# The bias of the merge gates as a one-row product on TensorE, and the gates' tanh straight from PSUM

## Chip, cores and metric

The kernel runs on all 8 cores of one Trainium2 chip. Each core computes 128 of the 1024 tokens, with no exchange between cores. The time is device microseconds of the slowest core. The profiler's record gives a span for each core, from its first to its last instruction, and the TensorE clock granted to it (1.00 is 2.4 GHz, 0.50 is 1.2 GHz).

## What is computed

One layer of a decoder trunk with three mixers side by side and a gated feed-forward network (D = 1024, f32):

```
h = rms_norm(x, norm_mix) * (1 + sc1) + sh1
u = h @ w_in                                    # split among the mixers
y_conv = conformer_conv(...)                    # GLU, 31 taps, LayerNorm, silu, @ conv_w_out
y_nsa  = nsa_mixer(...)                         # 8 heads: compressed, selected, window
y_lru  = rglru_block(...)                       # conv of 4, gated scan, @ lru_w_out
gm_conv, gm_nsa, gm_lru = split(sigmoid(h @ w_merge + b_merge), 3)
merged = gm_conv * y_conv + gm_nsa * y_nsa + gm_lru * y_lru
x = x + g1 * (merged @ w_out)
h2 = rms_norm(x, norm_ffn) * (1 + sc2) + sh2
a, b = split(h2 @ w_ffn_in, 2)
x = x + g2 * ((silu(a) * b) @ w_ffn_out)
out = rms_norm(x, final_norm)
```

The change touches the line of the merge gates: three gates of 1024 columns, for 128 tokens on the core, with a bias of 1024 values each.

## The kernel before

Every engine has its own instruction list, written out by hand, and engines wait for each other on semaphores that count.

Weights come in units of 512 KB (128 partitions of 1024 f32), in the order of the list UNITS, into a ring of 9 buffers (RAWU), to which the FFN adds four (RAWX). SyncE (SP) issues all of these loads in program order. A unit is loaded once the unit that was in its buffer has been used (slot_free, L311); w_mm counts the units that TensorE has used, and unit_used(name) (L307) gives the count to wait for. Units from fi00 on wait for out_nsa11 when their buffer is a new one.

After the projections comes the attention stage, eight steps u = 0 to 7, one for each head. In step u TensorE does scores(u + 1) into banks 0 to 3 (L1106 in fp32r with 64 rows, L1107 a small product), transposes of the exponentials of head u (turn_p, L1115, four groups), and values (L1127, 64 columns each). VectorE does maxima(u + 1) (L1628), ScalarE exps(u + 1) (L756) and the copies of transposed tiles out of PSUM (turned_p, L765). exps(u + 1) stands on ScalarE behind turned_p(u, 3).

Between these TensorE has filling work, FILL (L399). In steps 0 to 5 it is half a merge gate: (lru, 0), (lru, 1), (conv, 0), (conv, 1), (nsa, 0), (nsa, 1), 512 columns each, in four quarters of one unit (whole_two, L1060; the instruction is recorded at L1066; two f32 products, four instructions to a quarter). The first quarter follows scores(u + 1), the others stand between the transposes and the values. In step 0 the first two quarters stand ahead of scores(0) and the third ahead of scores(1). In steps 6 and 7 the filling work is the output products of lru and conv. All of it goes to bank 7. fill_used says that VectorE has emptied the bank.

VectorE empties a gate (used, L1668): it adds the bias BM, 128 partitions by 1024 columns, to bank 7 into GM (L1679). Its order in a step is: maxima(u + 1), taps of the convolution or other work, weights(u), rows of the modulation (mod_row, L1329, each a load of 512 KB into one of three buffers MP), used(gate), small_used, outputs(u), one or two rows more. small_used (steps 4 and 5) subtracts the LayerNorm's mean (L1691) or takes its variance; scores(6) and scores(7) wait for it (L1102), since the sums lie in a bank of scores.

ScalarE takes the tanh of a whole gate of 1024 columns in place, GM to GM (L775), at the ends of steps 2, 4 and 7. GM is used by add_branch (L1654) in steps 6 and 7 and after them; the sigmoid is made from the tanh as (tanh + 1), with the halves elsewhere.

The bias is loaded three times by load_b_merge (L461), one row of 4 KB spread over 128 partitions: once ahead of the gates' units, and after the loads of steps 1 and 3. The second and third wait for the last sum with the bias before them. In each step SP issues two rows of the modulation, two units, further rows, two units. A row waits until VectorE has used the row three before it.

Of the kernel before, what the change touches and what calls it, by code (L numbers as in the profile page):

```python
# [18 lines left out]
F32 = mybir.dt.float32  # L19
F32R = mybir.dt.float32r  # L20
ALU = mybir.AluOpType
ACT = mybir.ActivationFunctionType

NCORES = 8
P = 128
S = 1024
D = 1024
KT = D // P
NB = S // P
OWN = S - P  # L30
HW = 512
# [30 lines left out]
BRANCH = ("lru", "conv", "nsa")  # L62
# [69 lines left out]
def build(nc):  # L132
    def dram(name, shape, kind="ExternalInput"):
        return nc.dram_tensor(name, shape, F32, kind=kind).ap()
# [8 lines left out]
    bmerge_d = dram("b_merge", [3, D])  # L143
# [6 lines left out]
    with ctx:  # L150
        def at(name, shape, dt, kb):
            return nc.alloc_sbuf_tensor_at(name, shape, dt, offset=16512 + int(kb * KB))
# [4 lines left out]
        PS = ctx.enter_context(nc.psum_tensor("PS", [P, 8, HW], F32))  # L157
# [42 lines left out]

        OWNH = at("OWNH", [P, KT, NCV], F32, 116)
        OWN_ROWS = OWNH[:, :, HALO:NCV]
        BM = at("BM", [P, D], F32, 58.5)

        PB = at("PB", [P, 2, 1728], F32, 0)
        PT = at("PT", [P, 2, 4, P], F32, 13.5)
# [9 lines left out]
        GM = at("GM", [P, 3, D], F32, 22.5)  # L216
# [36 lines left out]
        ONES = at("ONES", [P, P], F32, CO + 3.625)  # L253
# [33 lines left out]
        s = {n: sem(n) for n in names}  # L287
# [19 lines left out]
        def unit_used(name):  # L307

            return s["w_mm"], PE_USED[AT[name]]
# [79 lines left out]
        for u in range(NST):  # L389
# [3 lines left out]
            if u % 2 == 0 and u:  # L393
# [5 lines left out]
        FILL = [[("gate", "lru", 0)], [("gate", "lru", 1)], [("gate", "conv", 0)], [("gate", "conv", 1)],  # L399
                [("gate", "nsa", 0)], [("gate", "nsa", 1)],  # L400
                [("out", "lru", 0), ("out", "lru", 1)], [("out", "conv", 0), ("out", "conv", 1)]]
        FILL_AT = {}
# [2 lines left out]
                FILL_AT[job] = len(FILL_AT)  # L405


        SMALL = {4: [("sum",)], 5: [("var",)]}
        SMALL_AT = {job: n for n, u in enumerate(SMALL) for job in SMALL[u]}
        SMALL_COL = {job: 3 * HW + P * (2 + i) for u in SMALL for i, job in enumerate(SMALL[u])}  # L410

# [12 lines left out]
        def _(sp):  # L424
# [36 lines left out]
            def load_b_merge(n):  # L461

                if n:
                    sp.wait_ge(s["fill_used"], FILL_AT["gate", BRANCH[n - 1], 1] + 1)
                else:
                    sp.wait_ge(*unit_used("vw"))
                    sp.wait_ge(s["own_ready"], 1)
                sp.dma_start(BM[:], bmerge_d[n].partition_broadcast(P)).then_inc(s["bm_loaded"], 16)

            for b in range(2):  # L470
                for i in range(HALF):
# [80 lines left out]
        def _(act):  # L552
# [206 lines left out]
            def turned_p(u, k):  # L759
                n = min(4, len(TILES) - 4 * k)  # L760
                q = NG * u + k
                if q >= 2:
                    act.wait_ge(s["att_pg"], q - 1)
                act.wait_ge(s["att_tg"], TI[u, k] + 1)
                act.activation(PT[:, q % 2, 0:n, :].rearrange("p a b -> p (a b)"),  # L765
                               PS[:, 4 + TI[u, k] % 2, 0:n * P], ACT.Copy).then_inc(s["att_ev"], 1)
# [2 lines left out]
                act.wait_ge(s["att_tg"], OI[u] + 1)  # L769
                act.activation(YN[:, u // 2, :], PS[:, 4 + OI[u] % 2, 0:P], ACT.Copy).then_inc(s["att_ev"], 1)  # L770

            def merge_gate(n):

                act.wait_ge(s["fill_used"], FILL_AT["gate", BRANCH[n], 1] + 1)
                act.activation(GM[:, n, :], GM[:, n, :], ACT.Tanh, scale=0.5).then_inc(s["gm_ready"], 1)  # L775


            MERGE_GATE_AT = (2, 4, 7)
            exps(0)
            for u in range(NST):  # L780

                turned_p(u, 0)
                turned_p(u, 1)
                if u == 5:
                    act.wait_ge(s["small_used"], SMALL_AT["sum",] + 1)
                    act.wait_ge(s["merged_step"], 1)
                    act.activation(CSQ[:], CACC[:], ACT.Square).then_inc(s["ln_sq"], 1)
                if u == 6:
                    act.wait_ge(s["ln_rec"], 1)
                    act.activation(RS[:], RS[:], ACT.Sqrt).then_inc(s["ln_rstd"], 1)  # L790
                turned_p(u, 2)
                turned_p(u, 3)
                if u < NST - 1:
                    exps(u + 1)
                if u - 1 in OI:
                    turned_o(u - 1)
                if u == 6:
                    act.wait_ge(s["ln_norm"], CC)
                    act.activation(CSQ[:], CACC[:], ACT.Tanh).then_inc(s["ln_tanh"], 1)
                if u in MERGE_GATE_AT:  # L800
                    merge_gate(MERGE_GATE_AT.index(u))
            act.wait_ge(s["g1_mm"], 1)
            act.activation(G1B[:], PS[:, 2:4, :], ACT.Copy, scale=0.5).then_inc(s["g1_ready"], 1)
            turned_o(NST - 1)
# [60 lines left out]
        def _(pe):  # L865
# [191 lines left out]
                parts = [(halves(f"{name}{i}", 2), (2 * i, 2 * i + 1), every) for i in QK]  # L1057
                rows(out, parts, ha, hb, 6 * n, 6 * n + 6).then_inc(s["w_mm"], 1)

            def whole_two(out, name, h, n, nk):  # L1060

                wait_raw(pe, f"{name}{n}")
                w = raw(f"{name}{n}").rearrange("p (k n) -> p k n", k=2)
                for i in range(2):
                    k = 2 * n + i
                    last = pe.matmul(out, h[:, k, :], w[:, i, :], start=(k == 0), stop=(k == nk - 1))  # L1066
                last.then_inc(s["w_mm"], 1)

            pe.wait_ge(s["own_ready"], 1)
# [4 lines left out]
            for n in QK:  # L1074
                whole_two(PS[:, 2, :], "q", OWN_ROWS, n, KT)
                if n == 1:
                    pe.wait_ge(s["lg_out"], 1)
                    pe.wait_ge(s["g_out"], 2)
                    for j in range(CC):
                        last = pe.transpose(PS[:, 4, j * P:(j + 1) * P], LGTOK[:, j * P:(j + 1) * P], IDENT[:])  # L1080
                    last.then_inc(s["lgt_mm"], 1)
            pe.wait_ge(s["wg_loaded"], 16)
            for k in range(KT):
                last = pe.matmul(PS[:, 3, 0:3 * HEADS], OWN_ROWS[:, k, :], WG[:, k, :], start=(k == 0), stop=(k == KT - 1))
# [3 lines left out]
            for j in range(GROUP):  # L1088
                last = pe.transpose(PS[:, 1, j * P:(j + 1) * P], QTOK[:, j * P:(j + 1) * P], IDENT[:])
            last.then_inc(s["qt_mm"], 1)  # L1090

            def scores(u):
# [3 lines left out]
                if u:  # L1096
                    pe.wait_ge(s["att_mx"], u)
                if u - 2 in SMALL:
                    pe.wait_ge(s["small_used"], SMALL_AT[SMALL[u - 2][0]] + 1)

# [40 lines left out]
            def fill(job, part):  # L1141

                kind = job[0]
                if part == 0:
                    if FILL_AT[job]:
                        pe.wait_ge(s["fill_used"], FILL_AT[job])
                    else:
                        pe.wait_ge(s["cv_ready"], 2)
                if kind == "gate":
                    whole_two(PS[:, 7, :], f"gate_{job[1]}{job[2]}", OWN_ROWS, part, KT)  # L1150
                    return
                if kind == "out":
                    pe.wait_ge(s["y_full" if job[1] == "lru" else "ln_silu"], 1)
                    out_products(PS[:, 7, :], *job[1:])
                    return

            def small(u):
                pe.wait_ge(s["att_mx"], u + 2)
                for job in SMALL[u]:
                    kind, a = job[0], SMALL_COL[job]  # L1160
# [25 lines left out]
            for u in range(NST):  # L1186
                jobs = FILL[u]
                gate = jobs[0][0] == "gate"
# [11 lines left out]
                for k in range(NG):  # L1200
                    if k == NG - 1 and u in SMALL:
                        small(u)
# [15 lines left out]
            spread(1, 0, "g2_mm")  # L1218

            pe.wait_ge(s["att_oo"], NST)  # L1220
            pe.wait_ge(s["fill_used"], len(FILL_AT))
            pe.wait_ge(s["att_ev"], OI[NST - 1] + 1)
            for h in range(2):
                out_products(PS[:, 6 + h, :], "nsa", h)
# [19 lines left out]
            for k in range(KT):  # L1244
                if k % 4 == 0:
                    pe.wait_ge(s["xn_ready"], k // 4 + 1)
                last = pe.transpose(PS[:, 4 + k // 4, (k % 4) * P:(k % 4 + 1) * P], XN2[:, k * P:(k + 1) * P], IDENT[:])
# [48 lines left out]
        def _(dve):  # L1296
# [357 lines left out]
            def add_branch(n, h, ps, signal=None):  # L1654

                cs = slice(h * HW, (h + 1) * HW)
                dve.wait_ge(s["gm_ready"], n + 1)
                if n == 0:
                    merged.link(dve.scalar_tensor_tensor(MERGED[:, cs], GM[:, n, cs], 1.0, ps, ALU.add, ALU.mult))
                    if signal:  # L1660
                        dve.sem_inc(s[signal], 1)
                    return
                merged.link(dve.scalar_tensor_tensor(TMP[:], GM[:, n, cs], 1.0, ps, ALU.add, ALU.mult))
                if signal:
                    dve.sem_inc(s[signal], 1)
                merged.link(dve.tensor_tensor(MERGED[:, cs], MERGED[:, cs], TMP[:], ALU.add))

            def used(job):  # L1668

                kind = job[0]  # L1670
                if kind == "gate":
                    dve.wait_ge(*unit_used(f"gate_{job[1]}{job[2]}3"))
                else:
                    dve.wait_ge(*unit_used(f"out_{job[1]}{job[2]}1"))
                if kind == "gate":
                    n, h = BRANCH.index(job[1]), job[2]
                    cs = slice(h * HW, (h + 1) * HW)
                    dve.wait_ge(s["bm_loaded"], 16 * (n + 1))
                    dve.tensor_tensor(GM[:, n, cs], PS[:, 7, :], BM[:, cs], ALU.add).then_inc(s["fill_used"], 1)  # L1679
                if kind == "out":  # L1680
                    add_branch(BRANCH.index(job[1]), job[2], PS[:, 7, :], "fill_used")

# [54 lines left out]
            for h in range(2):  # L1737
                cs = slice(h * HW, (h + 1) * HW)
# [7 lines left out]
            for h in range(2):  # L1746
                cs = slice(h * HW, (h + 1) * HW)
# [32 lines left out]
            for h in range(2):  # L1780
                cs = slice(h * HW, (h + 1) * HW)
# [8 lines left out]
            for h in range(2):  # L1790
                cs = slice(h * HW, (h + 1) * HW)
# [107 lines left out]
```

## Time and profile before

| | us |
|---|---|
| the two times of the kernel before | 489.78 and 512.79, median 501.29 |
| the profiled execution | 487.95 |
| span of its slowest core, core 0 | 486.2 |
| spans of the other cores | 475.7 to 483.5 |

| engine, core 0 | busy us | share of the span |
|---|---|---|
| TensorE | 426.9 | 88% |
| VectorE | 349.0 | 72% |
| ScalarE | 223.1 | 46% |

The time of the profiled execution is longer than the span of its slowest core by what lies around it. Busy shares are means over stages with different limits: the attention stage is about 120 us long, the FFN stage behind it a little more. TensorE's ends are modelled, so a gap between starts is the surer measure of one instruction. In the rows below PE is TensorE, DVE VectorE, ACT ScalarE, SPq SyncE's queue.

### The profile page before, as it was taken

To read this page: it belongs to the slowest core of one execution; us is meant where nothing else is said; L and a number is where in the kernel's file an instruction comes from. 1 tells how busy PE (TensorE), PEld (TensorE's weight loads), DVE (VectorE), ACT (ScalarE), POOL (GpSimd) and SP (SyncE) were. 2 spreads that over 40 slices of the span, in tenths; PEclk is the share of its full clock that TensorE was granted. 3 is DMA by queue.
4 is the path that set the end of the run, shared out by engine and by line. 5 is a ranking of instruction groups with operands and counts; after the bars stand their busy time and mean duration, and the time that the engine had idled before them with its cause. 6 is when DMAs were issued, how large, how long until landed. Compare 5 with 4: busy or idle time off the path is not lost.

```text
span 486.2 us, 5498 instructions; the slowest of 8 cores (475.7 to 486.2 us)
## 1 busy us (share of the span) xinstructions
PE 426.9 (88%) x1931; PEld 318.8 (66%) x1931; DVE 349.0 (72%) x647; ACT 223.1 (46%) x332; POOL 6.5 (1%) x24
## 2 busy tenths in 40 slices
PE   0656999999998579999999997999996999999884
PEld 0545888877786378656766676576543788887663
DVE  4879995575399905898987765583436689987765
ACT  2367352202463517433334323335224988777672
POOL 5000000000000000000000000000000000000000
PEclk9978899999998869999999997899999799999998
DMA  7999730417311922999479789747599499999961
GB/s 221 339 290 325 212 122 30 143 44 172 131 43 55 259 53 70 287 356 338 170 217 302 282 226 322 270 173 253 164 286 395 119 330 328 340 330 319 332 248 43
DMA packets 34571, 108.65 MB, mean 223 GB/s; under 512 B 7536, under 2 KB 8432, under 8 KB 34544
## 3 DMA queue, kind: packets, MB, share of 16 engines
q1 hardware_dynamic: 30384, 107.28, 67.0%
q10 hardware_dynamic: 4160, 1.03, 1.7%
q8 instruction: 15, 0.25, 0.2%
q14 instruction: 12, 0.10, 0.1%
HBM read 106.74 MB, written 0.52 MB: 221 GB/s over the span
## 4 chain that ended last, share of the span: by engine, by line
PE 71%; DMA 15%; DVE 6%; issue 3%; ACT 3%; SPq 1%; DVEq 0%; ACTq 0%
PE PS L1066 17%; PE PS L935 11%; PE PS L892 10%; PE PS L1049 9%; DMA RAWU<-units 8%; PE PS L1127 5%; PE PS L1106 5%; PE PS L1281 4%; DMA X<-x 3%; PE PS L1115 3%; PE PS L958 2%; DMA WM<-mod 2%; DMA ST<-ST 2%; PE PS L970 1%; SPq L445 1%
## 5 line engine op out<-in xcount | busy, mean ns | idle before, releaser
L1066 PE MATMUL PS<-RAWU,OWNH 128*128 128x512 f32 x128 | 62.3, 618 | 1.0 <-DMA RAWU<-units 1.0
L765 ACT ACTIVATE PT<-PS 128x512 f32<-128x512 f32 (+1 forms) x32 | 16.6, 542 | 71.0 <-PE PS L1115 71.0
L349 DVE TENSOR_TENSOR LOU<-RAWU,HIU 128x1024 fp32r<-128x1024 f32 x37 | 44.5, 1220 | 3.7 <-ACT HIU L343 3.5
L343 ACT ACTIVATE HIU<-RAWU 128x1024 fp32r<-128x1024 f32 x37 | 38.3, 1055 | 6.6 <-DMA RAWU<-units 6.2
L1329 DVE CUSTOM_DVE_ANT_0 MP<-MP,CROW,COLS 128x1024 f32<-128x1024 f32 x24 | 30.2, 1281 | 10.2 <-DMA MP<-mod_rest 10.0
L1066 PEld LDWEIGHTS PS<-RAWU,OWNH 128*128 128x128 f32 x128 | 23.2, 198 | 21.3 <-issue 18.8
L1520 DVE SCALAR_TENSOR_TENSOR CACC<-CVI,COLS,CACC 128x128 f32<-128x128 f32 x120 | 32.3, 346 | 0.0
L884 PE MATMUL PS<-IDENT,X 128*128 128x128 f32 x64 | 12.6, 369 | 22.5 <-DVE X L1316 22.5
L1127 PEld LDWEIGHTS PS<-V,PT 128*128 128x128 f32 x208 | 26.5, 192 | 8.7 <-issue 7.7
L892 PE MATMUL PS<-HH,HIU 128*128 128x512 f32 x64 | 27.0, 421 | 3.9 <-DVE HL L1361 3.8
L1127 PE MATMUL PS<-V,PT 128*128 128x64 f32 x208 | 26.2, 269 | 0.6 <-ACT PT L765 0.6
L892 PE MATMUL PS<-HH,LOU 128*128 128x512 f32 x64 | 26.5, 414 | 0.0
L884 PEld LDWEIGHTS PS<-IDENT,X 128*128 128x128 f32 x64 | 10.7, 193 | 24.1 <-issue 14.7
L892 PE MATMUL PS<-HL,HIU 128*128 128x512 f32 x64 | 26.2, 409 | 0.0
L349 DVE TENSOR_TENSOR LOX<-RAWX,HIU 128x1024 fp32r<-128x1024 f32 x15 | 18.2, 1221 | 10.3 <-ACT HIU L343 10.3
L349 DVE TENSOR_TENSOR LOU<-RAWU,HIX 128x1024 fp32r<-128x1024 f32 x18 | 21.6, 1220 | 3.6 <-ACT HIX L343 3.5
L935 PE MATMUL PS<-HH,HIU 128*128 128x512 f32 (+1 forms) x96 | 23.8, 392 | 0.0
L1329 DVE CUSTOM_DVE_ANT_0 WM<-WM,CROW,COLS 128x1024 f32<-128x1024 f32 x16 | 20.2, 1278 | 2.8 <-DMA WM<-mod 2.8
L1049 PE MATMUL PS<-HIU,H2H 128*128 128x512 f32 x52 | 21.1, 406 | 1.0 <-issue 1.0
L1049 PE MATMUL PS<-LOU,H2H 128*128 128x512 f32 x56 | 21.8, 390 | 0.0
L935 PE MATMUL PS<-HH,LOU 128*128 128x512 f32 (+1 forms) x96 | 21.2, 363 | 0.0
L935 PE MATMUL PS<-HL,HIU 128*128 128x512 f32 (+1 forms) x96 | 21.1, 362 | 0.0
(255 smaller groups left out, 933.2 us busy)
## 6 DMA issues: line engine op xcount, KB each, us to landing
RAWU<-units SPq DMA_DIRECT2D x119, 512.0 KB, 8.9
MP<-mod_rest SPq DMA_DIRECT2D x24, 512.0 KB, 7.4
RAWX<-units SPq DMA_DIRECT2D x21, 512.0 KB, 9.4
WM<-mod SPq DMA_DIRECT2D x16, 512.0 KB, 11.3
X<-x SPq DMA_DIRECT2D x8, 512.0 KB, 13.3
RAWU<-mod_rest SPq DMA_DIRECT2D x8, 512.0 KB, 5.6
BM<-b_merge SPq DMA_DIRECT2D x3, 512.0 KB, 6.5
ST<-ST ACTq DMA_DIRECT2D x4, 252.0 KB, 8.6
```

The source lines that it names most:

```text
L343: act.activation(high_half(name), raw(name), ACT.Copy).then_inc(s["w_hi"], 1)
L349: dve.tensor_tensor(low_half(name), raw(name), high_half(name).bitcast(F32), ALU.subtract).then_inc(s["w_lo"], 1)
L884: last = pe.transpose(out, X[:, i, k * P:(k + 1) * P], IDENT[:])
L892: ins = pe.matmul(PS[:, c + 4 * half, :], w[:, k % 2, c * P:(c + 1) * P], h[:, k, positions(half)], start=(k == 0 and n == 0), stop=(k == ...
L935: last = pe.matmul(out, w[:, k, :], h[:, k, a:a + n], start=(i == 0), stop=(i == 3 * KT - 1))
L1049: last = pe.matmul(out, h[:, k, :], w[:, i, cols], start=(n == 0), stop=(n == len(terms) - 1))
L1066: last = pe.matmul(out, h[:, k, :], w[:, i, :], start=(k == 0), stop=(k == nk - 1))
L1106: pe.matmul(flat[:, cols], x, y[r, cols], start=(n == 0), stop=(n == 2))
L1127: last = pe.matmul(PS[:, 6, br * HD:(br + 1) * HD], PT[0:m, (NG * u + k) % 2, n - 4 * k, :], v, start=(n == 0 or TILES[n - 1][0] != br), s ...
L1281: last = pe.matmul(PS[:, 6 + h, :], y[:, i % 2, f, :], w[:, 0, h * HW:(h + 1) * HW], start=(i == 0 and f == 0 and n == 0), stop=(i == NF - ...
L1329: return dve.tensor_tensor_reduce(w, w, CROW[:], 1.0, bias, ALU.mult, ALU.add, out)
L1520: ins = dve.scalar_tensor_tensor(CACC[:, c, :], src, w, CACC[:, c, :], ALU.mult, ALU.add)
```

## The change

The bias becomes a product: ONES (one row of 128) as the weights, one row of 512 bias values as the moving operand, into bank 7, as the first of the gate's accumulation. BM has one partition, and its load is 4 KB. VectorE's sum goes. ScalarE takes the tanh from bank 7 into GM, half a gate at a time, once TensorE has done the gate's last quarter, and ahead of exps(u + 1). TensorE waits for gm_ready, which counts halves now, before it fills bank 7 again. The second and third bias loads wait for TensorE's first quarter of the half before.

```diff
-        BM = at("BM", [P, D], F32, 58.5)
+        BM = at("BM", [1, D], F32, 58.5)
...
+        NGATE = sum(job[0] == "gate" for job in FILL_AT)
...
                 if n:
-                    sp.wait_ge(s["fill_used"], FILL_AT["gate", BRANCH[n - 1], 1] + 1)
+                    sp.wait_ge(*unit_used(f"gate_{BRANCH[n - 1]}10"))
...
-                sp.dma_start(BM[:], bmerge_d[n].partition_broadcast(P)).then_inc(s["bm_loaded"], 16)
+                sp.dma_start(BM[:], bmerge_d[n].unsqueeze(0)).then_inc(s["bm_loaded"], 16)
...
-            def merge_gate(n):
-
-                act.wait_ge(s["fill_used"], FILL_AT["gate", BRANCH[n], 1] + 1)
-                act.activation(GM[:, n, :], GM[:, n, :], ACT.Tanh, scale=0.5).then_inc(s["gm_ready"], 1)
-
-
-            MERGE_GATE_AT = (2, 4, 7)
+            def merge_gate(job):
+
+                n, h = BRANCH.index(job[1]), job[2]
+                act.wait_ge(*unit_used(f"gate_{job[1]}{h}3"))
+                act.activation(GM[:, n, h * HW:(h + 1) * HW], PS[:, 7, :], ACT.Tanh, scale=0.5).then_inc(s["gm_ready"], 1)
+
...
                 turned_p(u, 2)
                 turned_p(u, 3)
+                if FILL[u][0][0] == "gate":
+                    merge_gate(FILL[u][0])
                 if u < NST - 1:
                     exps(u + 1)
...
-                if u in MERGE_GATE_AT:
-                    merge_gate(MERGE_GATE_AT.index(u))
...
-            def whole_two(out, name, h, n, nk):
+            def whole_two(out, name, h, n, nk, biased=False):
...
-                    last = pe.matmul(out, h[:, k, :], w[:, i, :], start=(k == 0), stop=(k == nk - 1))
+                    last = pe.matmul(out, h[:, k, :], w[:, i, :], start=(k == 0 and not biased), stop=(k == nk - 1))
...
                 if part == 0:
-                    if FILL_AT[job]:
-                        pe.wait_ge(s["fill_used"], FILL_AT[job])
+                    if kind == "gate" and FILL_AT[job]:
+                        pe.wait_ge(s["gm_ready"], FILL_AT[job])
+                    elif kind == "gate":
+                        pe.wait_ge(s["cv_ready"], 2)
+                    elif FILL_AT[job] > NGATE:
+                        pe.wait_ge(s["fill_used"], FILL_AT[job] - NGATE)
                     else:
-                        pe.wait_ge(s["cv_ready"], 2)
+                        pe.wait_ge(s["gm_ready"], NGATE)
                 if kind == "gate":
-                    whole_two(PS[:, 7, :], f"gate_{job[1]}{job[2]}", OWN_ROWS, part, KT)
+                    if part == 0:
+                        pe.wait_ge(s["bm_loaded"], 16 * (BRANCH.index(job[1]) + 1))
+                        pe.matmul(PS[:, 7, :], ONES[0:1, :], BM[:, job[2] * HW:(job[2] + 1) * HW], start=True, stop=False)
+                    whole_two(PS[:, 7, :], f"gate_{job[1]}{job[2]}", OWN_ROWS, part, KT, biased=True)
                     return
...
-                dve.wait_ge(s["gm_ready"], n + 1)
+                dve.wait_ge(s["gm_ready"], 2 * n + h + 1)
...
-                if kind == "gate":
-                    n, h = BRANCH.index(job[1]), job[2]
-                    cs = slice(h * HW, (h + 1) * HW)
-                    dve.wait_ge(s["bm_loaded"], 16 * (n + 1))
-                    dve.tensor_tensor(GM[:, n, cs], PS[:, 7, :], BM[:, cs], ALU.add).then_inc(s["fill_used"], 1)
```

## Rows read from the trace of the kernel before

**Rows 1.** List of cores: span, mean granted TensorE clock.

```profile
core 0: 486.2 us, clock 0.946
core 1: 476.3 us, clock 0.956
core 2: 481.4 us, clock 0.958
...
core 7: 483.5 us, clock 0.961
```

**Rows 2.** Timeline of TensorE, cores 0 and 1: start, duration; the transposes of MERGED.

```profile
357.82 0.66 PE L1232 MATMUL PS<-IDENT,MERGED 128*128 128x128 f32 x4 [1.13 <-DVE MERGED L1666]
...
346.15 0.66 PE L1232 MATMUL PS<-IDENT,MERGED 128*128 128x128 f32 x4 [1.12 <-DVE MERGED L1666]
```

**Rows 3.** Chain of core 1 in order of time: start, duration, what.

```profile
291.07 2.60 PE PS L1106 x12
...
293.89 1.92 PE PS L1066 x4
...
296.68 1.72 PE PS L1066 x4
...
438.83 13.63 DMA RAWU<-units
```

**Rows 4.** Waits of TensorE, 222 to 345 us, cores 0 and 1: total, times, longest.

```profile
PE PS L1106 <- issue: 2.4, 1, 2.4
...
PE PS L1066 <- DVE GM L1679: 0.5, 1, 0.5
```

**Rows 5.** Timeline of VectorE on core 0 in step 4; idle time before in brackets.

```profile
295.83 1.28 DVE L1329 CUSTOM_DVE_ANT_0 MP<-MP,CROW,COLS 128x1024 f32<-128x1024 f32 x1 [5.25 <-DMA MP<-mod_rest]
...
297.04 0.69 DVE L1679 TENSOR_TENSOR GM<-PS,BM 128x512 f32<-128x512 f32 x1
297.64 0.68 DVE L1691 SCALAR_TENSOR_TENSOR CACC<-PS,CACC 128x512 f32<-128x512 f32 x1
```

**Rows 6.** Timeline of TensorE: end of scores(5) and scores(7), core 0, core 1.

```profile
282.80 0.38 PE L1107 MATMUL PS<-KC,QS 64*128 64x63 f32 x2
...
320.59 0.38 PE L1107 MATMUL PS<-KC,QS 64*128 64x63 f32 x2
...
277.73 0.38 PE L1107 MATMUL PS<-KC,QS 64*128 64x63 f32 x2
...
308.91 0.38 PE L1107 MATMUL PS<-KC,QS 64*128 64x63 f32 x2
```

**Rows 7.** SP's queue and slices of 1 us, core 0; last columns DMA share, GB/s.

```profile
280.07 0.33 SPq L468 DMA_DIRECT2D BM<-b_merge  x1
...
283.00:284.00 1.00, 1.00 (x4) 0.53 (x4) 0.67 (x1) 0.00 (x0) 0.00 (x0) 1.00 0.80 143
...
295.00:296.00 1.00, 1.00 (x8) 0.72 (x6) 0.17 (x1) 0.00 (x0) 0.00 (x0) 1.00 1.21 410
```

**Rows 8.** Stretches of core 0 (first) and core 2: PE, PEld, DVE, ACT, POOL, PEclk.

```profile
296.00:318.00 22.00, 19.57 (x81) 13.43 (x80) 14.27 (x30) 6.07 (x13) 0.00 (x0) 0.77 0.81 286
...
224.00:237.00 13.00, 13.00 (x73) 10.74 (x72) 12.79 (x43) 5.94 (x16) 0.00 (x0) 0.87 0.42 145
296.00:318.00 22.00, 22.00 (x110) 16.90 (x109) 17.71 (x45) 8.24 (x16) 0.00 (x0) 0.84 0.85 275
```

**Rows 9.** Timeline of core 0, step 1, TensorE and ScalarE; last, a gate's tanh.

```profile
248.55 1.88 PE L1066 MATMUL PS<-RAWU,OWNH 128*128 128x512 f32 x4
256.05 1.04 PE L1115 MATMUL PS<-IDENT,PB 128*128 128x128 f32 x8
...
249.09 1.14 ACT L756 ACTIVATE PB<-PB,SM 128x1024 f32<-128x1024 f32 x1
...
251.28 0.19 ACT L756 ACTIVATION_READ_ACCUMULATOR PB<-PB,SM 128x1 f32 x1
...
266.48 1.05 ACT L775 ACTIVATE GM<-GM 128x1024 f32<-128x1024 f32 x1
```

More of the change, by code:

```diff
@@ L1220, in _ @@
             pe.wait_ge(s["att_oo"], NST)
-            pe.wait_ge(s["fill_used"], len(FILL_AT))
+            pe.wait_ge(s["fill_used"], len(FILL_AT) - NGATE)
             pe.wait_ge(s["att_ev"], OI[NST - 1] + 1)
@@ L1670, in used @@
                 kind = job[0]
-                if kind == "gate":
-                    dve.wait_ge(*unit_used(f"gate_{job[1]}{job[2]}3"))
-                else:
+                if kind == "out":
                     dve.wait_ge(*unit_used(f"out_{job[1]}{job[2]}1"))
-                if kind == "gate":
-                    n, h = BRANCH.index(job[1]), job[2]
-                    cs = slice(h * HW, (h + 1) * HW)
-                    dve.wait_ge(s["bm_loaded"], 16 * (n + 1))
-                    dve.tensor_tensor(GM[:, n, cs], PS[:, 7, :], BM[:, cs], ALU.add).then_inc(s["fill_used"], 1)
                 if kind == "out":
```

## The prediction

> **What bounds the kernel now.** I read the list of cores first. The slowest, core 0, spans 486.2 us, core 7 483.5, core 2 481.4, core 1 476.3 [rows 1]. The profiled execution took 487.95, so 1.75 us lie outside the span of its slowest core.
>
> Next I asked what ties a core's span to the attention stage, in which every edit of this change lies (L1143 to L1225, L773, L1668). Its end is marked by the transposes of MERGED: the second group starts at 357.82 us on core 0 and at 346.15 on core 1 [rows 2]. Taken from the spans that leaves 128.4 and 130.2 us. What follows is thus nearly of one length on each core. The reason is in the code: the 66 FFN units may be loaded only once out_nsa11 is used, and the chain's longest piece late in core 1 is a wait of 13.63 us for these units [rows 3]. A microsecond won or lost in the attention stage therefore arrives at the end as one.
>
> Then the chain inside the stage. On core 1 it is TensorE piece after piece: scores, a quarter of a gate product, transposes, values [rows 3]. The waits of TensorE on core 1 between 222 and 345 us are a few tenths each; one is for VectorE's sum with the bias, 0.5 us [rows 4]. So for most cores TensorE alone bounds the stage, and VectorE and ScalarE have room. Core 0 shows one exception, a stop of 2.4 us before scores [rows 4].
>
> **That stop.** At 295.83 us VectorE starts a modulation row for which it had waited 5.25 us, then adds the bias (0.69), then subtracts the layer norm's mean (0.68, L1691), which ends at about 298.3 [rows 5]. Scores of the step after next wait for that (small_used, L1102), and start at 298.48. The granted clock from 296 to 318 us is 0.77 on core 0, the halved level for the first part of it [rows 8]. From the small product of step 5's scores to that of step 7's, core 0 takes 320.59 - 282.80 = 37.79 us, core 1 308.91 - 277.73 = 31.18 [rows 6]. The whole stop with its slow clock costs 6.6 us. Core 7 has one of the same kind.
>
> **Why the row was late, and what the change does to it.** SP's queue puts the bias load at 280.07 us, ahead of the two rows of that step: it had waited for the gate's sum on VectorE. While it runs, the DMA engines are 0.80 busy but move 143 GB/s; in the slice from 295 us, with unit and row loads alone, it is 410 [rows 7]. So 128 copies of one 4 KB row seem to move slowly. After the change the same place issues 4 KB and waits for TensorE's first quarter of the gate instead (unit gate_..10), long past by then. The rows and units behind it come up to 2.5 us sooner, and 512 KB are out of their way (at 410 to 143 GB/s 1.3 to 3.7 us). VectorE also drops 0.69 us between the late row and the mean. The mean on core 0 had to be about 2.3 us earlier for no stop at all. The sum of these is 4.5 to 6.9 us minus what the unit wait (the third row is queued behind a unit that waits for TensorE) keeps, so I count the stop as gone: -6.6 us on core 0, about as much on core 7, nothing on the other six. Their own late rows are only waited for by VectorE.
>
> **What is added.** Six products of one row by 512 columns, f32, each at the head of a gate. No such product is in this trace. The nearest is the f32 product of 128 rows by 512 columns: two instructions, and four take 1.72 us [rows 3], so 0.86 each. From above: 0.86 plus the passage between shapes. Four gate instructions that follow the 64-row scores take 1.92 instead of 1.72 [rows 3], 0.20 for one change of shape; with the one-row product the way goes from 64 rows over one to 128, one change more, and two more for the first gate, which follows 128-row work: 7 x 0.20 = 1.4. From below: an instruction of the scores, 64 rows and 512 columns in the fp32r form, takes some 0.23 us (12 of them, three narrow, in 2.60 [rows 3]); were the one-row product as quick, twelve cost 2.7. A negative price is excluded, since an instruction is added to a full engine. I take 6 x 0.86 + 1.4 = 6.6 us, since the type, which sets the two instructions, is that of the gate product, and keep 2.7 for the range. All of it is on the path of every core: the first stands between q's transposes and the first scores, the others ahead of a quarter that TensorE starts without a wait.
>
> The Trainium skill speaks here against the change: TensorEngine Tiling, Key Properties, says that switching the tiling mode, not just the tile, drains the engine. The 0.20 us behind the scores agrees. By the rule the sum is the 6.6 above, without it 5.2.
>
> **What is removed or moved.** VectorE loses 6 x 0.69 us [rows 5], all in time in which it waits for TensorE or rows: nothing beyond the stop above (on core 1 also the 0.5 us wait [rows 4]). ScalarE gets six tanh of 512 columns, about 0.6 each, for three of 1.05 [rows 9]. They now stand ahead of the next step's exponentials, waiting for the gate's last quarter, and what queues behind is exactly these exponentials. On core 0 in step 1: the last quarter runs from 248.55 to about 250.4, the tanh ends at about 251.0, exponentials, which took from 249.09 to 251.47, end at about 253.4; TensorE transposes them at 256.05 [rows 9]. 2.6 us of cover stay, plus the product's 0.86, so it costs nothing; without cover each step would lose what it is late by. The next gate waits for this tanh too (gm_ready); it starts one quarter (1.9 us) ahead of those transposes, some 3 us after the tanh: nothing. Tanh after exponentials loads no table in the present trace. The first bias load was not waited for and still isn't.
>
> **Sum.** Core 0: 486.2 - 6.6 + 6.6 = 486.2. Core 7: 483.5. Core 2, which has no stop: 481.4 + 6.6 = 488.0. The slowest becomes core 2 (its span of 481.4 [rows 1] is the third), and the time 488.0 + 1.75 = 489.8 us, 0.4% above the profiled one. The two times shown for before, 489.78 and 512.79, lie 23 us apart with their median midway; my sum is made for executions like the profiled one, to which the lower is near. A difference under 2% (10 us) a measurement of this kernel can't tell from none.
>
> **Rivals.**
> Stop stays (0.17). The third row of step 4 also sits behind a unit that waits for TensorE, which no edit frees; if some core still stops there, or at another late row, it pays both: 486.2 + 6.6 + 1.75 = 494.6. For it: all cores wait for rows in that step. Against: only two crossed the line, and these by 2.4 us.
> Clock falls in the gates (0.12), the slower side. The granted clock falls to half also without a stop: core 2 has TensorE busy throughout 296 to 318 and 0.84 granted, and 0.87 in 224 to 237 [rows 8]; losses of 3.5 and 1.7 us. Both stretches hold scores, transposes and 64-column values with few gate products. The change puts a one-row product between scores and gate, lengthening just such a stretch in five steps which now run at full clock. It decides beyond +2%, that is 8 us over my forecast: five falls of 1.7 on one core, 489.8 + 8.5 = 498.3. Against: the next gate quarter follows at once, and no step with a gate lost clock except after a stop.
> Product cheap (0.13). Twelve instructions at 0.23, or several of them overlapped: core 2 481.4 + 2.7, time 485.8. For it: one row of weights. Against: time there has followed columns and type.
> Others (0.06): exponentials late after all in a step with less cover, about 491 to 495; or the freed DMA time helps elsewhere, below 480.
> My forecast has 0.52, with 487 to 492 as its own range: 5.2 instead of 6.6 for the products, and core 2 with one fall of the clock more.
>
> **How the numbers follow.** 489.8 is the likeliest case. The range takes in the cheap product, with core 2's first fall absent (485.8 - 1.7 = 484.1), and above the stop and nearly all of the clock case, to 498.5. Faster by 2% would need 478: 0.04. Slower by 2% is over 497.7: part of the clock case and mishaps, 0.13. The rest 0.83.
>
> **What would show it.** TensorE with 12 one-row instructions of 0.43 us, gates 1.0 us longer from scores to scores; the span from the last transposes to the end still 128 to 131; no idle before scores of step 6 on any core and clock 1.00 there; exponentials ended before their transposes; rows of step 4 landed 3 us earlier relative to scores. I am wrong if the slowest core is one with a stop, if the granted clock of steps 1 to 5 is below 1, or if the cores without a stop don't grow by 5 to 7 us.

## The result and the profile after

The changed kernel is slower: ratio to before 1.021 (95% interval 1.0151 to 1.0268), some 10 us; whether the loss reaches 2% the interval leaves open. The median of 12 runs is 505.04 us (497.43 to 558.21), of 10 runs of before 491.47. Some executions, of before too, have a stage of some cores, mostly the FFN, at a granted clock of 0.81; the ratios leave out those that this makes longest (nearly all of e1 to e4), and of the profiled execution of the changed kernel (503.31 us), where it holds for the FFN stage of cores 6 and 7, I read the spans of cores 0 to 5 alone. The list of cores, to be set beside [rows 1]:

```profile
core 0: 497.7 us, clock 0.934
core 1: 493.3 us, clock 0.938
...
core 3: 489.7 us, clock 0.947
...
core 7: 501.6 us, clock 0.898
```

Core 1, which had no stop before, grew from 476.3 to 493.3 us. The transposes of MERGED say where, core 1's timeline again (L1239 is L1232 of before):

```profile
362.46 0.66 PE L1239 MATMUL PS<-IDENT,MERGED 128*128 128x128 f32 x4 [1.13 <-DVE MERGED L1673]
```

They start 16.3 us later than in [rows 2], and 130.8 us remain to the end, against 130.2. The loss lies ahead of the mark, and what comes behind it passes it on.

TensorE's timeline of core 1 shows what it is: first the gate of step 1, then that of step 2. L1107 ends the scores, L1156 is the new product, L1066 the gate's first quarter, L1115 the transposes behind it.

```profile
237.43 0.38 PE L1107 MATMUL PS<-KC,QS 64*128 64x63 f32 x2
237.74 1.12 PE L1156 MATMUL PS<-BM,ONES 1*128 1x512 f32 x2
238.79 1.98 PE L1066 MATMUL PS<-RAWU,OWNH 128*128 128x512 f32 x4
240.61 1.04 PE L1115 MATMUL PS<-IDENT,PB 128*128 128x128 f32 x8
...
252.63 0.38 PE L1107 MATMUL PS<-KC,QS 64*128 64x63 f32 x2
252.94 1.12 PE L1156 MATMUL PS<-BM,ONES 1*128 1x512 f32 x2
254.00 3.42 PE L1066 MATMUL PS<-RAWU,OWNH 128*128 128x512 f32 x4
257.21 1.33 PE L1115 MATMUL PS<-IDENT,PB 128*128 128x128 f32 x8
```

From the product's start to the quarter's start are 1.05 us. But the gate's first quarter takes 257.21 - 254.00 = 3.21 us in step 2, where it took 240.61 - 238.79 = 1.82 in step 1. Slices of 1 us of core 1 give the reason in their clock column, the third from the right (PE busy is the second value):

```profile
252.00:253.00 1.00, 1.00 (x9) 0.84 (x7) 0.74 (x2) 0.05 (x1) 0.00 (x0) 1.00 1.00 410
...
255.00:256.00 1.00, 1.00 (x2) 0.34 (x1) 0.97 (x8) 0.00 (x0) 0.00 (x0) 0.50 0.00 0
...
258.00:259.00 1.00, 1.00 (x7) 0.76 (x6) 0.93 (x6) 0.80 (x2) 0.00 (x0) 1.00 0.57 111
```

The granted clock drops to 1.2 GHz while TensorE is busy without a gap, right behind scores and one-row product, and is back at 2.4 GHz within 4 us. This step is 1.7 us longer by it. In the last of several slow steps, and in one that stands alone, the clock stays low for longer (nearly 7 us in step 5 of core 1), and the step is 3.3 us longer. On each of the eight cores, two to five of the five first quarters behind scores(2) to scores(6) are slow in this way, 27 of 40, and a core's slow steps add up to 6.6 to 10.1 us. Before, three of the 40 were slow, all three behind scores(6) and a wait of TensorE ahead of them: on cores 0 and 7 the stop, and on core 5 a wait of only 0.21 us:

```profile
293.02 0.46 PE L1106 MATMUL PS<-KH,QH 64*128 64x512 f32 x1 [0.21 <-issue]
...
295.76 3.60 PE L1066 MATMUL PS<-RAWU,OWNH 128*128 128x512 f32 x4
```

The rest went mostly as meant. TensorE waited for nothing that was added, and no core stopped before scores(6). Its waits on core 1, 205 to 350 us:

```profile
PE PS L1127 <- ACT PT L766: 0.6, 2, 0.3
PE PS L1106 <- DVE SM L1637: 0.6, 1, 0.6
```

The exponentials, behind the tanh on ScalarE's timeline of core 1, end at 252.05, and their transposes start at 257.21; 1.4 us of that cover come from the slow quarter:

```profile
249.19 0.60 ACT L777 ACTIVATE GM<-PS 128x512 f32<-128x512 f32 x1 [1.27 <-PE PS L1066]
249.68 1.14 ACT L757 ACTIVATE PB<-PB,SM 128x1024 f32<-128x1024 f32 x1
...
251.86 0.19 ACT L757 ACTIVATION_READ_ACCUMULATOR PB<-PB,SM 128x1 f32 x1
```

On VectorE of core 0, which had the stop of 2.4 us before, a row of step 4 is still waited for 6.21 us, but the mean behind it waits for TensorE's sum (L1174) now, and not TensorE for it:

```profile
302.31 1.28 DVE L1336 CUSTOM_DVE_ANT_0 MP<-MP,CROW,COLS 128x1024 f32<-128x1024 f32 x1 [6.21 <-DMA MP<-mod_rest]
...
305.49 0.69 DVE L1691 SCALAR_TENSOR_TENSOR CACC<-PS,CACC 128x512 f32<-128x512 f32 x1 [1.89 <-PE PS L1174]
```

The row starts 12.1 us behind the last product of scores(5), where it was 13.0 before ([rows 5] against [rows 6]): only 1 us sooner. That core 0 no longer stops it thus owes in part to TensorE, which comes to scores(6) 2.7 us later than at full clock and without the product. What the smaller loads do alone is seen in e11 below.

### The profile page after: what moved, and what is told of

The parts are those of the page before. It is cut to its first block, busy times and chain, and to the rows that moved or that the text cites. A ratio compares the mean times of both kernels' runs of the same rounds, so it can differ in the third digit from the quotient of the medians.

```text
span 501.6 us, 5513 instructions; the slowest of 8 cores (489.7 to 501.6 us)
## 1 busy us (share of the span) xinstructions
PE 450.5 (90%) x1943; PEld 331.9 (66%) x1943; DVE 343.9 (69%) x641; ACT 220.8 (44%) x335; POOL 6.5 (1%) x24
## 4 chain that ended last, share of the span: by engine, by line
PE 84%; DMA 6%; DVE 5%; ACT 2%; issue 2%; SPq 0%; DVEq 0%; ACTq 0%
PE PS L1066 20%; PE PS L1049 14%; PE PS L935 10%; PE PS L892 10%; PE PS L1288 6%; PE PS L1127 5%; PE PS L1106 4%; PE PS L993 3%; PE PS L1115 3%; DMA X<-x 3%; PE PS L958 2%; DMA WM<-mod 2%; DMA ST<-ST 1%; PE PS L1156 1%; PE PS L970 1%
## 5 line engine op out<-in xcount | busy, mean ns | idle before, releaser
L1066 PE MATMUL PS<-RAWU,OWNH 128*128 128x512 f32 x128 | 68.4, 672 | 0.0
L1066 PEld LDWEIGHTS PS<-RAWU,OWNH 128*128 128x128 f32 x128 | 24.5, 207 | 26.9 <-issue 26.8
L884 PE MATMUL PS<-IDENT,X 128*128 128x128 f32 x64 | 10.8, 328 | 23.2 <-DVE X L1323 23.2
L884 PEld LDWEIGHTS PS<-IDENT,X 128*128 128x128 f32 x64 | 9.2, 171 | 24.5 <-issue 14.4
L1049 PE MATMUL PS<-HIU,H2H 128*128 128x512 f32 x52 | 23.6, 454 | 1.0 <-issue 1.0
L1049 PE MATMUL PS<-LOU,H2H 128*128 128x512 f32 x56 | 24.2, 433 | 0.0
L1049 PE MATMUL PS<-HIU,H2L 128*128 128x512 f32 x52 | 23.3, 448 | 0.0
L757 ACT ACTIVATE PB<-PB,SM 128x1024 f32<-128x1024 f32 (+2 forms) x24 | 18.3, 765 | 8.6 <-DVE SM L1637 8.6
```

What stands on the lines that cost most here:

```text
L884: last = pe.transpose(out, X[:, i, k * P:(k + 1) * P], IDENT[:])
L1049: last = pe.matmul(out, h[:, k, :], w[:, i, cols], start=(n == 0), stop=(n == len(terms) - 1))
L1066: last = pe.matmul(out, h[:, k, :], w[:, i, :], start=(k == 0 and not biased), stop=(k == nk - 1))
```

## The experiments

A measure that looks at the attention stage alone is the time from the last product of scores(0) to that of scores(7), from start to start as in [rows 6], taken on each core. The third column has the last five of its seven intervals, from scores(2) to scores(7), where no clock falls; each holds one gate product, and the expectations call them steps 2 to 6. The fourth column counts the gates' first quarters in these intervals that took over 2.1 us from start to start, on eight cores in one execution of each kernel; the others took 1.7 to 1.8.

| kernel | product at a gate | scores(2) to (7), five intervals, us | slow first quarters, of 40 | scores(0) to (7), us: all cores, median | ratio, 95% interval |
|---|---|---|---|---|---|
| before | none | 14.1 14.7 14.1 15.8 15.4 | 3 | 89.3 to 96.9, 90.5 | 1 |
| changed | 1 row, head | 15.2 15.8 15.2 16.8 16.4 | 27 | 100.5 to 104.0, 102.3 | 1.021 (1.015 to 1.027) |
| e8, the same | 1 row, head | as above | 24 | 100.5 to 104.0, 100.6 | 1.017 (1.009 to 1.026) |
| e3, e10: before plus | 1 row, head | as above | 25 and 26 | 99.4 to 106.2, 102.2 and 102.0 | 1.024 (1.020 to 1.029) |
| e1, e12 | 1 row, inside | 15.4 16.0 15.4 17.0 16.6 | 5 and 2 | 94.9 to 98.3, 96.5 and 95.7 | 1.006 (1.003 to 1.009) |
| e7 | 64 rows, head | 15.0 15.3 15.0 16.3 16.3 | 2 | 92.4 to 95.8, 92.5 | 1.005 (1.001 to 1.009) |
| e2, e9 | 128 rows, head | 15.0 15.6 15.0 16.6 16.2 | 3 and 0 | 92.9 to 94.7, 94.6 and 93.0 | 1.005 (1.001 to 1.009) |
| e5 | 128 rows, fp32r | 14.4 15.0 14.4 16.0 15.6 | 1 | 89.8 to 91.5, 90.7 | 0.998 (0.993 to 1.003) |
| e4, e11 | none | 14.1 14.7 14.1 15.8 15.4 | 1 and 1 | 88.7 to 90.4, 89.5 and 88.7 | 0.993 (0.989 to 0.997) |
| e6: before, other loads | none | 14.1 14.7 14.1 15.8 15.4 | 3 | 89.4 to 91.0, 90.5 | 0.995 (0.990 to 0.999) |

The ratios are those of e8, e10, e12, e7, e9, e5, e11 and e6; e1 to e4 have none and give only their attention stage. In step 0 a fall of the clock that costs 1.7 us stands on one to six of the cores of every kernel, before too (four); it comes without the change as well.

**Where the product stands (e1, e12).** It goes to the middle of the gate's second quarter, between two 128-row products.

```diff
+                    if i and between:
+                        between()
-                    last = pe.matmul(out, h[:, k, :], w[:, i, :], start=(k == 0 and not biased), stop=(k == nk - 1))
+                    last = pe.matmul(out, h[:, k, :], w[:, i, :], start=(k == 0), stop=(k == nk - 1))
```

Expected:

> The changed kernel with the bias product moved from the head of a gate into the middle of its second quarter, so that it stands between two 128-row products of 512 columns and no longer behind the scores; the load of the next bias waits for that quarter. Theory A (the product's own time is small, 1.05 us each, and the rest of the loss is the clock that falls behind scores plus one-row product): the first quarter of each gate takes 1.9 us again, the granted clock of steps 1 to 5 is 1.00 on cores at full power, four or five falls of 1.7 us are saved, and the time is 6 to 9 us under that of the changed kernel: ratio to before 1.00 to 1.008. Theory B (the added time and the waits on gm_ready cost the 10 us, whatever the place): ratio stays at 1.02.

> The one-row product in the middle of the second quarter once more, for a time at full clock in the FFN stage. Its steps were 15.4, 16.0, 15.4, 17.0 and 16.6 us: 1.24 us a product, no fall in most. 7.4 us on the cores without a stop, less what the stop gave on the slowest: ratio 1.003 to 1.011.

TensorE on core 1 of e12, step 2; L1068 is the gate, L1158 the product, L1129 the values:

```profile
251.80 1.02 PE L1068 MATMUL PS<-RAWU,OWNH 128*128 128x512 f32 x2
252.76 1.12 PE L1158 MATMUL PS<-BM,ONES 1*128 1x512 f32 x2
253.81 1.13 PE L1068 MATMUL PS<-RAWU,OWNH 128*128 128x512 f32 x2
254.77 1.00 PE L1129 MATMUL PS<-V,PT 128*128 128x64 f32 x8
```

No first quarter of this core is slow. On all cores two of 40 are, both on core 0, behind scores(4) and scores(6), and five in e1. The product costs more time by itself, 1.24 us a step instead of 1.05, since both neighbours are now of another shape (0.96 instead of 0.86 us for each half of the quarter), yet the stage is 5 to 6 us shorter than the changed kernel's.

**How many rows it has (e2, e9, e7).** The same place and columns, with zeros in the further rows.

```diff
-        BM = at("BM", [1, D], F32, 58.5)
+        BM = at("BM", [P, D], F32, 58.5)
...
-                        pe.matmul(PS[:, 7, :], ONES[0:1, :], BM[:, job[2] * HW:(job[2] + 1) * HW], start=True, stop=False)
+                        pe.matmul(PS[:, 7, :], ONES[:], BM[:, job[2] * HW:(job[2] + 1) * HW], start=True, stop=False)
```

(e7 has ONES[0:64, :] and BM[0:64, ...].) Expected:

> The changed kernel with the bias product at the same place and of the same length, but over 128 rows: the bias tile has 128 partitions, zero outside the first. Theory A1 (what counts is how few rows of the array the product uses): the clock no longer falls in steps 2 to 5, ratio 1.00 to 1.01. Theory A2 (what counts is that any further 0.9 to 1.1 us stand between scores and gate, or where in time the gate falls): the falls stay, ratio about 1.02. The product itself should take 0.86 to 1.05 us in both.

> The product over 128 rows at the head once more, for a time at full clock in the FFN stage, which its first run did not give. Its steps were 15.0, 15.6, 15.0, 16.6 and 16.2 us, six products of 0.86, no falls behind them; six times 0.86 is 5.2 us on the cores without a stop before, whose place among the slowest the cores with the stop lose: ratio 1.000 to 1.006.

> The changed kernel with the bias product over 64 rows at the head of a gate, the shape class of the scores that precede it; other rows than the first zero. If few rows of the array count as little work for the clock, this lies between: product 0.86 to 1.0 us, falls in some of the steps 2 to 5 (one to three on a core); with falls as often as with one row, it is not the rows that count but the change to a third shape; with none, 64 rows are enough.

Step 2 of e9 (core 2: L1157, gate L1067, transposes L1116), then of e7 (core 0):

```profile
251.27 1.12 PE L1157 MATMUL PS<-BM,ONES 128*128 128x512 f32 x2
252.24 1.88 PE L1067 MATMUL PS<-RAWU,OWNH 128*128 128x512 f32 x4
253.95 1.04 PE L1116 MATMUL PS<-IDENT,PB 128*128 128x128 f32 x8
```

```profile
253.59 0.66 PE L1157 MATMUL PS<-BM,ONES 64*128 64x512 f32 x1
253.61 0.38 PE L1108 MATMUL PS<-KC,QS 64*128 64x63 f32 x2
254.09 0.59 PE L1157 MATMUL PS<-BM,ONES 64*128 64x512 f32 x1
254.61 1.98 PE L1067 MATMUL PS<-RAWU,OWNH 128*128 128x512 f32 x4
256.43 1.04 PE L1116 MATMUL PS<-IDENT,PB 128*128 128x128 f32 x8
```

With 128 rows there is nothing to pay but some 0.9 us an interval, and with 64 rows 0.5 to 0.9; the lower figure is that of intervals like the one shown, in which the first of its two instructions starts beside the last small product of the scores (L1108). The gate's first quarter takes 1.7 to 1.8 us in nearly all intervals. I had expected one to three falls a core with 64 rows in steps 2 to 5; there were none, but in step 6 two cores lost 3.3 us each, the clock falling already in the product. In e2 three cores lost 1.7 us each in one interval, in e9 none. So what makes the clock fall in 24 to 27 of 40 quarters is neither the added time nor its place in time: it is the product of one row behind scores of 64. The few falls that the other kernels have come without such a product too (e4, e6, e11), and what decides on them is open. What lies between 1 and 64 rows wasn't tried.

**The product alone (e3, e10).** Before, with a one-row product at each gate's head whose values the gate overwrites; bias, sum, loads and tanh as before.

```diff
+                    if part == 0:
+                        pe.matmul(PS[:, 7, :].rearrange("p (a b) -> p a b", a=4), ONES[0:1, :], OWN_ROWS[0:1, 0:4, :], start=True, stop=True)
                     whole_two(PS[:, 7, :], f"gate_{job[1]}{job[2]}", OWN_ROWS, part, KT)
```

> The kernel before with nothing changed but a one-row product of 512 columns at the head of each gate, whose values are overwritten by the gate's own start. Theory A: it brings the falls of the clock by itself, and keeps the stop before scores(6) on one or two cores or hides it in the falls: ratio 1.02 to 1.03, as the whole change or a little worse. Theory B (the new place of the tanh and the waits for it cause the loss): ratio at most 1.013, six products of 1.05 us.

> The kernel before plus a one-row product at the head of each gate once more, for a time at full clock in the FFN stage. Its steps were those of the changed kernel; so the ratio should be the changed kernel's, 1.015 to 1.027. If the changed kernel's other edits cost time too, this one lies under it by as much.

Step 4 of e10, core 0:

```profile
290.99 1.12 PE L1151 MATMUL PS<-OWNH,ONES 1*128 1x512 f32 x2
292.04 3.68 PE L1066 MATMUL PS<-RAWU,OWNH 128*128 128x512 f32 x4
```

It gives the whole loss, 1.024. It also has no stop before scores(6), though its loads are those of before. The late row, the one of step 4 that VectorE waits for last ahead of the mean, starts 9.8 to 12.0 us behind scores(5), where it was 9.6 to 13.0 before, and the interval to scores(6) is 1 to 3 us longer on TensorE; that this gives the row time enough is my reading.

**All but the product (e4, e11).** The changed kernel with the line of the product taken out; the bias is left out of the gates.

> The changed kernel without the bias product (the bias is left out of the gates); everything else stays: 4 KB loads, tanh from PSUM, the waits. Theory A: steps 1 to 5 at full clock, no stop before scores(6), the slowest core 3 to 7 us faster than before: ratio 0.985 to 0.995. Theory B: the tanh ahead of the exponentials and gm_ready cost time, ratio over 1.00.

> The changed kernel without the product (the bias is left out of the gates) once more, for a time at full clock in the FFN stage. Its steps were those of the kernel before on a core without a stop, on all cores: ratio 0.985 to 0.996, like the kernel with half loads (0.9946).

Its intervals are those of a core without a stop before, but for core 5 in e11 and core 3 in e4, which lost 1.7 us behind scores(4), and the ratio is 0.993. The late row of step 4 starts 7.1 to 9.9 us behind scores(5), 2.5 us sooner than before in the mean. TensorE's waits on core 0 of e11, which answer to [rows 4]; the stop of 2.4 us is gone:

```profile
PE PS L1127 <- ACT PT L766: 0.6, 2, 0.3
PE PS L1106 <- DVE SM L1636: 0.6, 1, 0.6
```

**The loads alone (e6).** Before, with six loads of half a gate's bias, 256 KB each, whose place in BM is long free when SP comes to them.

```diff
-                if u in (1, 3):
-                    load_b_merge((u + 1) // 2)
+                if 1 <= u <= 4:
+                    load_b_half(u + 1)
```

> The kernel before with nothing changed but the loads of the bias: six of 256 KB, one half of a gate each, issued at the end of a step's list and no longer ahead of the next rows. Theory of the stop (the rows of step 4 are late since a slow 512 KB load and SP's wait stand ahead of them): no core stops before scores(6), that step takes 15.8 us on all cores, and cores 0 and 7 gain 6 to 7 us; ratio 0.985 to 0.99 where the FFN stage runs at full clock. Rival (VectorE's own load, with the sum still in it, is what makes the mean late): one or two cores still stop, ratio 1.00.

SP's queue on core 0, to be set beside [rows 7], then VectorE in step 4 beside [rows 5]:

```profile
271.34 0.43 SPq L470 DMA_DIRECT2D BM<-b_merge  x1
271.82 0.90 SPq L460 DMA_DIRECT2D MP<-mod_rest  x2
```

```profile
287.19 1.28 DVE L1332 CUSTOM_DVE_ANT_0 MP<-MP,CROW,COLS 128x1024 f32<-128x1024 f32 x1 [2.40 <-DMA MP<-mod_rest]
289.67 0.69 DVE L1694 SCALAR_TENSOR_TENSOR CACC<-PS,CACC 128x512 f32<-128x512 f32 x1 [0.58 <-PE PS L1170]
```

No core stops before scores(6), and the kernel is a little faster than before: 0.995 (0.990 to 0.999). I had expected 0.985 to 0.99: the stop cost core 0 more than the slowest core's time could gain, as in e11. The late row starts 7.9 to 10.2 us behind scores(5). Two cores stop for 1.1 and 0.2 us one step later, before scores(7), behind a row that is waited for there. The load still stands ahead of step 4's rows in the queue; what is gone is SP's wait and half its bytes. Which of the two did it wasn't separated.

**A cheap product (e5).** 128 rows in fp32r, one instruction, its bias copied to fp32r by ScalarE.

```diff
-                        pe.matmul(PS[:, 7, :], ONES[0:1, :], BM[:, job[2] * HW:(job[2] + 1) * HW], start=True, stop=False)
+                        pe.matmul(PS[:, 7, :], ONESR[:], BM[:, job[2] * HW:(job[2] + 1) * HW], start=True, stop=False)
```

> The changed kernel with the bias product in fp32r over 128 rows (all but the first zero), one instruction where the f32 product has two; the bias is rounded to fp32r. One load of all three bias rows, ahead of the gates. By the rows theory no fall of the clock; by the count of instructions 0.23 to 0.43 us a gate. Steps 2 to 6 of 14.4, 15.0, 14.4, 16.0 us (the changed kernel without the product: 14.1, 14.8, 14.1, 15.8), attention 1.5 to 2.5 us longer than before without the stop; where the FFN runs at full clock the slowest core 3 to 5 us below before. If TensorE's own time weren't what the product costs, the steps would stay at 15.0 and more as with the f32 product of 128 rows.

Step 2 of core 0, product L1158 and gate L1068:

```profile
251.99 0.50 PE L1158 MATMUL PS<-BM,ONESR 128*128 128x512 f32 x1
252.33 1.88 PE L1068 MATMUL PS<-RAWU,OWNH 128*128 128x512 f32 x4
```

The intervals are 0.2 to 0.3 us longer than without a product, as expected. One of 40 quarters lost the clock (core 5, behind scores(6), 3.07 us). The ratio is 0.998 (0.993 to 1.003), no difference from before, where I had expected 3 to 5 us less.

**The changed kernel again (e8).**

> The changed kernel once more, on the same chip as the others of this job, to see which step lengths and falls repeat: three to five gate quarters at half clock on each core, attention ending 10 to 16 us later than in the kernel before on cores without a stop there, ratio 1.015 to 1.03.

It repeats: two to five slow gate quarters on each core, 1.017. From the mark to the end it has 127.8 to 131.4 us.

## Why the prediction was wrong

**Wrong: that the clock would stay.** The step that failed is the term for the added product, "6 x 0.86 + 1.4 = 6.6 us": it holds the product's own time and puts the clock of the work behind it at nothing. The runs show 1.05 us a gate for the product, as forecast, and beside it 6.6 to 10.1 us a core in the attention stage from two to five falls of the clock. By the times, the changed kernel and e9, equal but for the rows of the product, differ by 1.2 to 1.6% (6 to 8 us), and e9 and e11, which has no product, by 1.3% (6 us, six products of 0.86 and a little).

The rival "Clock falls in the gates", with 0.12, was the right one, but not in all it said. Its place was right. Its price was five falls of 1.7 us, 8.5 in all, and 498.3 us; the executions that the ratio is made of lie between 497 and 504. That the sum fits is in part luck, since a fall costs 1.7 or 3.3 us and there are two to five of them. Its mechanism was half right: it had the stretch between scores and gate lengthened, but a product of 64 or 128 rows, which lengthens it nearly as much, leaves the clock alone. It takes the one row.

What I had set against it was misread. That "no step with a gate lost clock except after a stop" doesn't hold in the trace of before. The 0.87 of core 2 in 224 to 237 us [rows 8] is step 0, and its last gate quarter is slow there, 2.34 us from start to start instead of 1.72:

```profile
227.85 2.50 PE L1066 MATMUL PS<-RAWU,OWNH 128*128 128x512 f32 x4
```

Four cores have that, and all eight have the wait of 0.6 us ahead of scores(1). And on core 5 a wait of 0.21 us was enough for a quarter of 3.4 us, though the prediction has "nothing on the other six" cores. What the trace did show is that scores alone brought no fall behind scores(2) to scores(5); it held nothing of scores with a one-row product behind them.

**Right: the product's own time.** 1.05 us a gate where I had 1.06 after the first; the sum of 0.86 and 0.20 for a change of shape holds. With 128 rows the 0.20 disappears, as it must if it belongs to the shape, and between two quarters of 128 rows, where both neighbours are of another shape, it is there twice (1.24). The Trainium skill's rule (TensorEngine Tiling, Key Properties) that switching the mode drains the engine agrees with this: 0.19 us a switch.

**Right: the forecast without the falls.** 489.8 against 487.95 is 1.004. The kernel that has a product at the same place and keeps its clock, e9, gives 1.005 (1.001 to 1.009), with 0.86 us a product where the forecast had 1.1.

**Right, but smaller than it looks: the stop.** It went (no idle before scores(6) on any core) and with it 6.6 us on core 0. The time gained less, 0.7% or 3.7 us (e11), since another core becomes the slowest; the prediction had counted with core 2 for that reason. The rows of step 4 came 2.5 us sooner in the mean in e11, where I had 3. That the bias loads are a cause is shown by e6. That the stop also goes where only the steps are longer (e10) I hadn't seen, and in the changed kernel both are at work.

**Right: what was costed at nothing.** I had 2.6 us of cover for the exponentials plus the product's 0.86. Core 1 of the changed kernel has 3.6 in step 1 (236.97 to 240.61), and 5.2 in step 2, where the clock fell. TensorE felt no wait on gm_ready. e11 has all of this but the product and is faster than before.

**Right: the mark.** From the last transposes of MERGED to the end, 127.4 to 133.2 us pass on every core of before and of e5 to e12 and on cores 0 to 5 of the changed kernel.

## What to carry to other kernels

On an engine that is full, price an added matmul twice: by its columns, and by what it does to the clock of the work behind it. Of the products tried here the one over a single row was the dearest way to add 512 values; the same product padded with zero rows took less time and left the clock alone in nearly all steps. Before trading VectorE work for TensorE work, look which of them the stage is waiting for: here the VectorE sum cost TensorE a wait of 0.5 us at most on a core [rows 4], and what made two cores stop was its load or SP's wait for it. Six smaller loads took the stop before scores(6) away without touching the arithmetic.

## What the runs showed that I had not expected

With TensorE busy throughout, the granted clock falls to 0.50 for 3 to 7 us behind 2.8 us of 64-row scores and 1.05 us of a one-row product, in 24 to 27 of 40 places (changed, e8, e3, e10: two to five on each core). If the product has 64 or 128 rows of which all but one are zero, it is none to three of 40 (e7, e2, e9), about as often as with no product at all (e4, e11: one each; e6: three). The values play no visible part: e3 and e10 multiply rows of h, the changed kernel the bias. Broadcast loads stay slow when halved: 256 KB of one row for 128 partitions took 7.6 to 9.9 us in the median of a core's six loads (e6), against 4.7 to 6.5 for the three of 512 KB before, which stood at other places in the queue.
